# One 512-column product in place of two of 256 for the query and key columns of the first layer

### What is the reference?

```python
def mlstm_mixer(xn, w_in, conv_w, gate_b, out_norm, w_out):
    p = xn @ w_in
    qk = jax.nn.silu(centred_depthwise_conv(p[..., :MLSTM_QK_CH], conv_w))
    v = p[..., off:off + H * MLSTM_DV]
    ...
    return (jax.nn.sigmoid(o) * h) @ w_out

def reference(x, ...):
    for i in range(2):                       # layer 0: mLSTM, layer 1: latent attention
        xn = rmsnorm(x, norm_mix[i])
        ...
        x = x + y
        x = x + moe_ffn(rmsnorm(x, norm_ffn[i]), router_w, router_b, moe_w_gate[i], moe_w_up[i], moe_w_down[i])
    return x
```

### Which lines change?

In blocks 1 to 3 the high part of the weights is multiplied by both token parts in one matmul of 512 columns: the high tokens go to the first half of the bank, the low tokens to the second half. For that the two token parts lie in one tile, at the addresses that they had. The low part of the weights times the high tokens is then added to the second half of the bank. Afterwards ScalarE copies the second half of the bank to SBUF, and VectorE adds the first half to it before the scaling. Block 0 keeps its three passes.

```diff
--- before.py
+++ after.py
@@ -240,9 +240,9 @@
 
         X = sb("X", [P, NT, D])
         XN = sb("XN", [P, NT, D])
-        XTH = sb("XTH", [P, DC, SEQ], f32r)
-        over_at = top[0]
-        XTL = sb("XTL", [P, DC, SEQ], f32r)
+        XT_BOTH = sb("XT_BOTH", [P, 2, DC, SEQ], f32r)
+        XTH, XTL = XT_BOTH[:, 0, :, :], XT_BOTH[:, 1, :, :]
+        over_at = top[0] - DC * SEQ * 4
         HI = [sb(f"HI{s}", [P, UNIT_K, UNIT_C], f32r) for s in range(2)]
 
         OV = [at(f"OV{s}", over_at + s * UNIT_K * UNIT_C * 4, [P, UNIT_K, UNIT_C]) for s in range(4)]
@@ -785,28 +785,42 @@
                         pe.wait_ge(sem("x0_hi"), NT * n + NT)
                     if b == 1 and n == 0:
                         pe.wait_ge(sem("roots_copied"), 1)
+                    if b:
+                        for ch in range(4):
+                            if b >= 2 and n == 0:
+                                pe.wait_ge(sem("qk_free"), 4 * (b - 2) + ch + 1)
+                            for kk in range(UNIT_K):
+                                k = UNIT_K * n + kk
+                                pe.matmul(PS[:, 4 * (b % 2) + ch, :], HI[u % 2][:, kk, ch * P:(ch + 1) * P],
+                                          XT_BOTH[:, :, k, :], start=k == 0, stop=False)
+                        pe.wait_ge(sem("lo_ready"), u + 1)
+                        for ch in range(4):
+                            for kk in range(UNIT_K):
+                                k = UNIT_K * n + kk
+                                last = pe.matmul(PS[:, 4 * (b % 2) + ch, SEQ:2 * SEQ], LO[PLACE[u]][:, kk, ch * P:(ch + 1) * P],
+                                                 XTH[:, k, :], start=False, stop=k == DC - 1)
+                        last.then_inc(used, 1)
+                        continue
                     for p, (weights, tokens) in enumerate(((HI[u % 2], XTH), (HI[u % 2], XTL), (LO[PLACE[u]], XTH))):
-                        if b == 0 and p == 1:
+                        if p == 1:
                             pe.wait_ge(sem("x0_low"), n + 1)
                             pe.wait_ge(sem("x1_low"), n + 1)
                         if p == 2:
                             pe.wait_ge(sem("lo_ready"), u + 1)
-                        if b == 0 and n == 3 and p == 1:
+                        if n == 3 and p == 1:
                             spread_roots()
                         for ch in range(4):
-                            if b >= 2 and n == 0 and p == 0:
-                                pe.wait_ge(sem("qk_free"), 4 * (b - 2) + ch + 1)
                             for kk in range(UNIT_K):
                                 k = UNIT_K * n + kk
-                                last = pe.matmul(PS[:, 4 * (b % 2) + ch, 0:SEQ], weights[:, kk, ch * P:(ch + 1) * P],
+                                last = pe.matmul(PS[:, ch, 0:SEQ], weights[:, kk, ch * P:(ch + 1) * P],
                                                  tokens[:, k, :], start=k == 0 and p == 0, stop=k == DC - 1 and p == 2)
                     last.then_inc(used, 1)
-                    if b == 0 and n < 2:
+                    if n < 2:
                         if n == 1:
                             pe.wait_ge(sem("vectors_loaded"), 16 * 5)
                         for t in range(NT):
                             turn_first(2 * n + 4 + t)
-                    if b == 0 and n == 1:
+                    if n == 1:
                         pe.wait_ge(sem("x0_tmp"), 6)
                         pe.transpose(PS[:, 7, 0:V_ROWS], ROWS[0:V_ROWS, :], IDENT[0:V_ROWS, 0:V_ROWS])
                         pe.transpose(PS[:, 7, 128:144], ROWS2[:, :], IDENT[0:16, 0:16]).then_inc(sem("vectors_turned"), 1)
@@ -1296,9 +1310,18 @@
                 act.wait_ge(sem("conv_done"), c + 1)
                 act.activation(a_["SGC"][:, c % 2, :], a_["CT"][:, c % 2, :], ACT.Sigmoid).then_inc(sem("conv_sig"), 1)
 
+            def half_copy(c):
+
+                act.wait_ge(sem("unit_used"), U_QK + 4 * (c // 4) + 4)
+                if c >= 6:
+                    act.wait_ge(sem("qk_free"), c - 1)
+                act.activation(a_[("T1", "T2")[c % 2]], PS[:, c % 8, SEQ:2 * SEQ], ACT.Copy).then_inc(sem("halves_copied"), 1)
+
             for u in range(3, U_V + 4):
                 if u > 3:
                     high(u)
+                if u >= 8:
+                    half_copy(u - 4)
                 if u == 3:
                     act.wait_ge(sem("roots_spread"), 1)
                     act.activation(RSB[:, :], PS[:, 7, 0:SEQ], ACT.Copy).then_inc(sem("roots_copied"), 1)
@@ -1692,7 +1715,12 @@
                 p = c % 2
                 dve.wait_ge(sem("unit_used"), U_QK + 4 * (c // 4) + 4)
                 dve.wait_ge(sem("roots_copied"), 1)
-                tt(PAD[:, p, 1:SEQ + 1], PS[:, c % 8, 0:SEQ], RSB[:, :], ALU.mult).then_inc(sem("qk_free"), 1)
+                product = PS[:, c % 8, 0:SEQ]
+                if c >= 4:
+                    dve.wait_ge(sem("halves_copied"), c - 3)
+                    link(tt(PAD[:, p, 1:SEQ + 1], product, a_[("T1", "T2")[p]], ALU.add))
+                    product = PAD[:, p, 1:SEQ + 1]
+                tt(PAD[:, p, 1:SEQ + 1], product, RSB[:, :], ALU.mult).then_inc(sem("qk_free"), 1)
                 dve.wait_ge(sem("qk_free"), c + 1)
                 if c >= 2:
                     dve.wait_ge(sem("qk_ready"), c - 1)
```

### What did one profiled run look like?

How to read it: one execution, slowest core, us unless ns; L and a number is a source line. 1 busy time by engine, 2 the same in 40 slices (tenths; PEclk the granted TensorE clock), 3 DMA queues, 4 the chain that set the end, 5 groups by cost and what they waited for, 6 DMA issues and landing times.

```text
span 1718.4 us, 21017 instructions
## 1 busy us (share of the span) xinstructions
PE 1682.0 (98%) x8797; PEld 1075.5 (63%) x8797; DVE 759.9 (44%) x1281; ACT 494.0 (29%) x661; POOL 54.2 (3%) x32
## 2 busy tenths in 40 slices
PE   9999999999999999999999999999999999999997
PEld 8998777887444443443359999988744443444343
DVE  6775577854222222222256767684522222222222
ACT  6434456543200000000044565664330000000000
POOL 3000000000000000000021000010000000000000
PEclk9999999999999999999999999999999999999999
DMA  8755534366999999999994545454699999999996
GB/s 293 255 188 172 171 123 142 128 211 256 404 400 425 428 427 428 428 428 427 428 368 160 161 134 159 147 175 159 249 417 400 424 427 427 428 429 427 425 428 273
DMA packets 109529, 531.71 MB, mean 309 GB/s; under 512 B 12517, under 2 KB 29433, under 8 KB 78713
## 3 DMA queue, kind: packets, MB, share of 16 engines
q1 hardware_dynamic: 109056, 530.17, 78.5%
q10 hardware_dynamic: 344, 0.13, 0.0%
q0 software_dynamic: 32, 0.02, 0.0%
HBM read 528.20 MB, written 2.10 MB: 309 GB/s over the span
## 4 chain that ended last, share of the span: by engine, by line
PE 86%; DMA 10%; DVE 1%; ACT 1%; issue 1%; SPq 0%; ACTq 0%; DVEq 0%
PE PS L694 31%; PE PS L1012 20%; PE PS L1044 12%; PE PS L974 7%; PE PS L801 5%; DMA WIDED<-in_moe_w_up 3%; DMA DOUBLE<-in_moe_w_up 3%; DMA WIDED<-in_moe_w_down 2%; PE PS L987 2%; DMA DOUBLE<-in_moe_w_down 2%; PE PS L988 1%; PE PS L893 1%; PE PS L1177 1%; PE PS L1151 1%; PE PS L1156 0%
## 5 line engine op out<-in xcount | busy, mean ns | idle before, releaser
L1012 PE MATMUL PS<-DOUBLE,AREA 128*64 128x512 f32 x1312 | 357.9, 595 | 6.7 <-DMA DOUBLE<-in_moe_w_up 5.4
L1635 DVE TENSOR_TENSOR LO<-ring,HI 128x2048 fp32r<-128x2048 f32 (+1 forms) x124 | 266.9, 2153 | 169.8 <-ACT HI L1258 169.5
L1258 ACT ACTIVATE HI<-ring 128x2048 fp32r<-128x2048 f32 (+1 forms) x124 | 223.7, 1804 | 271.2 <-PE PS L694 229.6
L1012 PE MATMUL PS<-OVD,AREA 128*64 128x512 f32 x480 | 216.3, 596 | 9.7 <-issue 5.3
L1976 DVE TENSOR_TENSOR X<-PS,X 128x512 f32<-128x512 f32 x128 | 82.2, 685 | 317.5 <-PE PS L988 317.5
L1012 PEld LDWEIGHTS PS<-DOUBLE,AREA 128*64 128x64 f32 x1312 | 109.7, 137 | 155.8 <-issue 155.3
L1044 PE MATMUL PS<-DOUBLE,AREA 128*64 128x512 f32 x640 | 170.0, 595 | 1.3 <-DMA DOUBLE<-in_moe_w_down 0.5
L694 PE MATMUL PS<-HI,XTH 128*128 128x512 f32 (+1 forms) x672 | 159.5, 379 | 0.2 <-ACT XTH L1432 0.2
L694 PE MATMUL PS<-LO,XTH 128*128 128x512 f32 (+1 forms) x672 | 152.7, 368 | 0.0
L694 PE MATMUL PS<-HI,XTL 128*128 128x512 f32 (+1 forms) x672 | 152.6, 368 | 0.0
L1012 PEld LDWEIGHTS PS<-OVD,AREA 128*64 128x64 f32 x480 | 62.7, 137 | 132.5 <-issue 132.5
(11 more groups left out here) (303 smaller groups left out, 1804.5 us busy)
## 6 DMA issues: line engine op xcount, KB each, us to landing
DOUBLE<-in_moe_w_gate SPq DMA_DIRECT2D x40, 2048.0 KB, 22.1
DOUBLE<-in_moe_w_down SPq DMA_DIRECT2D x30, 2048.0 KB, 23.0
ring<-in_a_w_in SPq DMA_DIRECT2D x48, 1024.0 KB, 5.1
DOUBLE<-in_moe_w_up SPq DMA_DIRECT2D x24, 2048.0 KB, 22.1
WIDED<-in_moe_w_up SPq DMA_DIRECT2D x13, 2048.0 KB, 23.0
OVD<-in_moe_w_up SPq DMA_DIRECT2D x12, 2048.0 KB, 20.5
ring<-in_b_w_in SPq DMA_DIRECT2D x32, 768.0 KB, 4.4
OVD<-in_moe_w_down SPq DMA_DIRECT2D x11, 2048.0 KB, 18.0
```

The source lines that it names most:

```text
L1012: last = pe.matmul(PS[64 * e:64 * e + 64, up, :], m_["XG"][:, c, 64 * e:64 * e + 64], slot(units[e])[:, kk, :], start=(c == 0), stop=(c == ...
L1258: act.activation(HI[s % 2][:, :, 0:n], ring[PLACE[u]][:, :, 0:n], ACT.Copy).then_inc(sem("hi_ready"), 1)
L1635: tt(LO[PLACE[u]][:, :, 0:n], ring[PLACE[u]][:, :, 0:n], HI[s % 2][:, :, 0:n], ALU.subtract)\
```

### How fast was the old version?

| what | value |
|---|---|
| time, median of 3 runs | 1719.69 us (1717.86 to 1722.07) |
| span of the profiled execution | 1718.4 us |
| TensorE matmul busy | 1682.0 us (98%) |
| VectorE, ScalarE busy | 759.9 us (44%), 494.0 us (29%) |
| query and key products (L801) | 768 matmuls, starts from 11.2 to 106.0 us |
| share of L801 in the chain that ended last | 5% |

### What did the forecast say?

The prediction took TensorE to be the limit in blocks 1 to 3: 192 dropped matmuls x 14 ns = 2.7 us, added work free, so 1719.7 - 2.7 = 1717.0 us, range 1713.5 to 1720.5.

### What happened to the run time?

Run time stayed within half a per cent, down by 0.18%.

The changed kernel takes 1717.64 us (median of 14 runs, 1715.93 to 1720.37) against 1720.39 us before (14 runs, 1717.86 to 1723.89): 2.75 us less, a ratio of 0.9982 with a 95% interval from 0.9975 to 0.999, that is 1.7 to 4.3 us. The profiled execution took 1716.1 us by its span.

A forecast was written before the change was run, and what follows sets the result against it.

The forecast's parts named there:

- What a dropped matmul saves: Query and key products, blocks 1 to 3: about 14 ns per dropped matmul, 192 in all, 2.7 us off the path.
- TensorE is the limit there: Blocks 1 to 3, before 106 us: matmuls follow without a gap; the only wait up to 340 us is 0.7 us, later.
- The added copies and adds lie in slack: Twelve ScalarE copies (0.4 us each) and twelve VectorE adds (0.42 us) fit in idle room, with no new wait expected.
- the slow case: VectorE's longer step outlasts a unit; TensorE waits about 0.5 us in 12 units: about 1723 us; slower had chance 0.05.
- the 1 us that the prediction allowed: At a block's first chunk the copy holds back the next high part by under 1 us, covered by slack.
- 3.6 us of such slack: Before the change, a unit's low part, started at 102.53 us, was said done 3.6 us before its low pass.
- A lead from the first layer reaches the end: Up to the expert stage unit counts release everything, weight transfers too, so the 2.7 us arrives at the end nearly whole.
- the columns cost what they did: On TensorE, fused columns cost as before; only dropping a matmul saves, 120 ns at 256 columns against 226 ns at 512.

### Why was the prediction right, and where a size was off?

**The main cause.** The kernel became 2.75 us faster (1720.39 to 1717.64 us; ratio 0.9982, 0.9975 to 0.999) because TensorE issues 192 matmuls fewer on a path that it sets by itself. In the changed blocks a unit of weights (512 rows by 512 columns) went from 5.77 to 5.57 us, and from the first changed block to the output projection the layer takes 293.3 us instead of 295.6 us, 2.3 us less: 12 ns for each matmul dropped. With each 512-column product split into two of 256 again, and all else of the change kept, the unit was 5.76 us and the time that of the kernel before (ratio 1.0002, 0.9994 to 1.0011). A dropped matmul takes its weight load along; which of the two the 12 ns belong to was not separated.

**What the total does and does not show.** The range forecast, 1713.5 to 1720.5 us, also holds the 1720.39 us of the kernel before, so the time alone would not tell the gain from none. The unit's length and the split products do. The closeness of 2.7 forecast and 2.75 measured is partly luck: the forecast started from a median of 1719.69 us over 3 runs, and the step from 14 to 12 ns below would make it 2.3 us.

**What a dropped matmul saves: right in kind, somewhat large.** The prediction took 240 - 226 = 14 ns from the starts of 256 and 512 column matmuls, 2.7 us in all, and forecast 1717.0 us. The stage shows 12 ns and 2.3 us: a pass of 16 fused matmuls took 3.65 us, 228 ns each, slightly more than the 226 ns of the value products. The measured 2.75 us, with 1.7 to 4.3 us as its interval, holds both sizes.

**TensorE is the limit there: right.** Before and after the change its only wait from 20 to 340 us was 0.7 us, in a later routine.

**The added copies and adds lie in slack: right, with one row misread.** They take 0.37 and 0.42 us each. Leaving out all twelve of both left the unit at 5.57 us and the time at 0.9977 of the kernel before, which the changed kernel's 0.9982 does not differ from. The wait forecast as the slow case, VectorE's step outlasting a unit, did not appear. At the end of the last changed block the high part started 0.79 us behind the running unit's start instead of 0.25 us, so the copy and the sigmoid behind it held it back by about 0.5 us, under the 1 us that the prediction allowed. The low part of that unit was ready 3.5 us before its pass, where it had been 4.5 us. The prediction read 3.6 us of such slack in the kernel before for the unit ahead of it; its times, done at 104.82 us and pass at 109.73 us, make it 4.9 us, so there was more room than it said.

**A lead from the first layer reaches the end: right, and tested at larger sizes.** The expert stages move their weights at some 427 GB/s with the DMA engines busy all the time, so that they might swallow a lead. They do not. With one of three passes left out of twelve units of the value columns, from the first changed block to the output projection took 14.7 us less and the kernel was 15.6 us faster (13.9 to 19.3). With the fused products cut into quarters the same stretch was 39.8 us longer and the kernel 40.7 us slower (38.0 to 43.8). The queue that issues weight transfers waits mostly for units that TensorE has used (532.8 us of its waits for one line of matmuls alone), so the transfers can begin as much earlier or later as TensorE does. For a lead of 2 us itself only the medians show it.

**Where the view of cost was incomplete.** The prediction let the columns cost what they did and added a fixed cost per matmul. Starts 120, 173 and 226.5 ns apart for 256, 384 (layer two) and 512 columns fit that: 0.416 ns a column, at a granted clock of 1.00, the 2.4 GHz level, and 13 ns beside. It gives 67 ns for 128 columns, but products cut to 128 columns took 111 ns each. So there is a floor. The kernel before has it too, and it does not go with the columns: matmuls of 16 columns, each with its own load of 128 x 128 weights, also start 111 ns apart, 0.33 us for three:

```profile
435.68 0.26 PE L944 MATMUL PS<-MK,ONE_R 128*128 128x16 f32 x1
435.79 0.26 PE L945 MATMUL PS<-MK,TRI_R 128*128 128x16 f32 x1
435.90 0.26 PE L947 MATMUL PS<-MK,ONE_R 128*128 128x16 f32 x1
436.01 0.26 PE L948 MATMUL PS<-MK,ONE_R 128*128 128x16 f32 x1
```

Matmuls of 256 columns lie just above that floor, and the width of the weights does not hold them. The kernel before has 48 of them in a row with weights of 128 columns and, in layer two, 48 with weights of 64 columns, whose loads take 134 ns on record instead of 188 ns. Both take 5.60 us to the next product, 117 ns each:

```profile
127.87 0.28 PE L671 MATMUL PS<-XTH,WG_hi 128*128 128x256 f32 x1
133.47 0.86 PE L694 MATMUL PS<-HI,XTH 128*128 128x512 f32 x3
914.78 0.28 PE L671 MATMUL PS<-XTH,WKR_hi 128*64 128x256 f32 x1
920.38 0.86 PE L694 MATMUL PS<-HI,XTH 128*128 128x384 f32 x4
```

What makes the floor stays open. In "TensorE: Matmul & The Clock Gate" the Trainium skill gives the time of a weight load as its columns divided by 1.2, in ns (section "LDWEIGHTS (loading the stationary operand)"), which is an estimate of 107 ns for the 128 columns here. By that rule the weight load would be the floor, and the measured 111 ns is near it. That the load and not something else holds these matmuls was not separately tried. Against it as a rule for every load stand eight transposes of 40 columns in the kernel before (177.11 to 177.73 us): each has a load of 128 columns on record and takes 78 ns.

The same page of the Trainium skill puts the gap of an isolated matmul, as against a stream of loads and matmuls like this one, at its columns over 2.4 plus 2.5 ns (section "Back-to-back issue gap"); carried over to this stream, 192 dropped matmuls would save an estimated 0.5 us. The trace differs: 13 ns beside the columns in the value products, and 12 ns saved, so the measurement decides.

### What carries over to other kernels?

Where TensorE sets the pace, two products with the same stationary weights can be fused into one of 512 columns, and the price of a dropped matmul is read from the starts of both widths in the trace: here 12 ns out of 120 ns, 0.2 us per unit of 5.8 us, and no more. That the halves must be added afterwards cost nothing measurable here, where the engines that do it stayed ahead of TensorE. The gain would be far larger from a narrower start: in these kernels, from 128 to 512 columns the fused work went from 7.10 to 3.65 us a unit, so widths under 256 columns are the ones to look for first.

### What was not expected of the hardware?

- A matmul of 128 columns takes 111 ns, nearly the 120 ns of 256 columns. Half the columns saved 9 ns, and matmuls of 16 columns start no closer together than those of 128.
- A wait can cost more than its length. In the kernel with a value pass left out TensorE waited 3.79 us, and the granted clock then fell: 0.50 of full speed, the 1.2 GHz level, from 148 to 152 us, where it had been 1.00 before the wait. The passes of 1.81 us behind it took 3.58 and 2.87 us, so 2.8 us came on top of the wait. These are the stretches (us, then busy us and count of each engine; the number behind POOL is the granted clock, then DMA share and GB/s):

```profile
132.00:144.00 12.00, 12.00 (x69) 10.39 (x68) 8.10 (x17) 7.84 (x9) 0.00 (x0) 1.00 0.50 169
148.00:152.00 4.00, 3.35 (x8) 2.70 (x9) 2.67 (x2) 1.90 (x2) 0.00 (x0) 0.50 0.00 0
152.00:156.00 4.00, 4.00 (x14) 3.17 (x13) 1.75 (x2) 1.91 (x1) 0.00 (x0) 0.69 0.54 164
156.00:170.00 14.00, 14.00 (x63) 11.60 (x62) 7.65 (x4) 8.82 (x6) 0.00 (x0) 1.00 0.80 256
```

- Two single profiles don't show a gain of 2 us through the expert stages. The changed kernel's first expert product began 1.2 us earlier than before (439.64 against 440.88 us), but the low part of layer two's compressed keys 0.3 us later (931.9 against 931.6 us), and the span ended 2.3 us shorter. The clock fell in different places: to 0.70 from 432 to 436 us in the changed kernel, to 0.57 from 1252 to 1256 us in the one before; in the other kernel it was 1.00 at that time. Only the runs' medians, and larger leads, show that the gain passes through.
